# Turning x one step sooner, and the gate work of the second strip in other groups

### Which function is being tuned?

```python
def rms_norm(x, g):
    y = xf * lax.rsqrt(jnp.mean(xf * xf, axis=-1, keepdims=True) + EPS)
    return y * g

h = rms_norm(x, mix_norm_g[i])
z = h @ w_in[i]
mq, mk, mv, mo, mi, mf, fq, fk, fv, ff = jnp.split(z, split_points, axis=-1)
ig = mi + mlstm_gate_bias[i, :MLSTM_HEADS]
lf = jax.nn.log_sigmoid(mf + mlstm_gate_bias[i, MLSTM_HEADS:])
logf = jax.nn.log_sigmoid(ff + fox_f_bias[i])     # both logs are summed along the sequence
...
c_act = jax.nn.silu(c)                            # conditioning of the second block
mod = c_act @ w_mod[l] + b_mod[l]
```

### What does the change do?

TensorE turns the second quarter of x ahead of the first group, the third after group 0 and the fourth after group 2 (they were turned after groups 0, 2 and 4). ScalarE and VectorE scale the third and the fourth quarter beside groups 0 and 2 instead of 2 and 4. In the second strip the gate block moves from behind group 4 to behind group 2, the gate sums and logs from group 5 to 4, the scans from 6 to 5, and the activation of the conditioning vector from 6 to 2, now ahead of the logs.

```diff
--- before.py
+++ after.py
@@ -718,8 +718,8 @@
 
             def in1_norm(n, j):
 
-                if (n, j) in ((0, 2), (0, 4)):
-                    x_hi(2 + (j - 2) // 2)
+                if (n, j) in ((0, 0), (0, 2)):
+                    x_hi(2 + j // 2)
                 if (n, j) in ((0, 3), (0, 4)):
                     k = j - 3
                     for t in range(2):
@@ -731,11 +731,11 @@
                 if (n, j) == (1, 0):
                     wait("gate_loaded", 16)
                     gate_hi(g_raw, GATES)
-                if (n, j) == (1, 6):
-                    wait("par_loaded", 16)
+                if (n, j) == (1, 2):
                     wait("c_loaded", 16)
                     nc.scalar.activation(c_row[:, :], c_row[:, :], ACT.Silu).then_inc(S["cact_made"], 1)
-                if (n, j) == (1, 5):
+                if (n, j) == (1, 4):
+                    wait("par_loaded", 16)
                     gate_half(spare("in1a", 1), GATES)
                     wait("gate_sum")
                     log_sigmoid_parts(mix[0:GATES, 72, :], mix[0:GATES, 73, :], "gate_ln")
@@ -1254,8 +1254,8 @@
 
             def in1_norm(n, j):
 
-                if (n, j) in ((0, 2), (0, 4)):
-                    scaled_lo(x_turned(2 + (j - 2) // 2), "mix_norm_g", 2 + (j - 2) // 2)
+                if (n, j) in ((0, 0), (0, 2)):
+                    scaled_lo(x_turned(2 + j // 2), "mix_norm_g", 2 + j // 2)
                 if (n, j) == (0, 4):
                     wait("row_sq", 2)
                     whole_mean(IN1, 2)
@@ -1280,7 +1280,7 @@
                     steps.do(V.tensor_tensor(g, g, in1_rstd[0:GATES, :], ALU.mult))
                     V.tensor_scalar(g, g, par[0:GATES, N_PAR:N_PAR + 1], None, ALU.add).then_inc(S["gate_sum"], 1)
                     steps.mark(V.memset(mix[0:GATES, 74, :], 1.0))
-                if (n, j) == (1, 6):
+                if (n, j) == (1, 5):
                     wait("gate_sum")
                     wait("gate_ln")
                     log_f = mix[0:GATES, 73, :]
@@ -1873,11 +1873,12 @@
             turn_x(0)
             for _ in range(10):
                 M(PS[:, 0, 0:P], ones[:, :], ident[:, :], start=True, stop=True)
+            turn_x(1)
 
             def in1_norm(n, j):
                 ps = spare("in1a", n)
-                if n == 0 and j in (0, 2, 4):
-                    turn_x(1 + j // 2)
+                if n == 0 and j in (0, 2):
+                    turn_x(2 + j // 2)
                 if (n, j) == (0, 1):
                     wait("consts", 2)
                 if (n, j) == (0, 6):
@@ -1887,7 +1888,7 @@
                     ins.then_inc(S["rstd_spread"], 1)
                 if (n, j) == (0, 7):
                     wait("rstd_copied")
-                if (n, j) == (1, 4):
+                if (n, j) == (1, 2):
                     pe.wait_ge(evac_done, layers["in1a"].n0 + 3)
                     gate_block(ps, GATES)
                 if (n, j) == (1, 7):
```

### What did one profiled run look like?

How to read it: one execution, slowest core, us unless ns; L and a number is a source line. 1 busy time by engine, 2 the same in 40 slices (tenths; PEclk the granted TensorE clock), 3 DMA queues, 4 the chain that set the end, 5 groups by cost and what they waited for, 6 DMA issues and landing times.

```text
span 2481.0 us, 35240 instructions
## 1 busy us (share of the span) xinstructions
PE 2445.1 (99%) x12982; PEld 2096.7 (85%) x12982; DVE 1763.5 (71%) x2366; ACT 1159.3 (47%) x1291; POOL 123.3 (5%) x230
## 2 busy tenths in 40 slices
PE   8999999999999999999999999999999999999998
PEld 7788888888888888888887888887888888888887
DVE  5588777688888888677755767777677777775444
ACT  5454445544444444444455445455544444444443
POOL 0000000000000000011101100000000000000000
PEclk9999999999999999999999999999999999999999
DMA  7688775588888888799866555678566666666665
GB/s 251 188 263 253 237 231 191 168 280 276 288 276 280 283 271 288 255 309 311 282 194 147 172 161 161 177 237 238 173 186 191 186 186 187 186 187 198 199 191 165
DMA packets 265297, 552.27 MB, mean 223 GB/s; under 512 B 21352, under 2 KB 22656, under 8 KB 265072
## 3 DMA queue, kind: packets, MB, share of 16 engines
q1 hardware_dynamic: 229344, 442.55, 56.8%
q0 software_dynamic: 28096, 102.82, 13.2%
q10 hardware_dynamic: 7760, 5.56, 0.9%
HBM read 548.73 MB, written 2.14 MB: 222 GB/s over the span
## 4 chain that ended last, share of the span: by engine, by line
PE 91%; DVE 4%; DMA 2%; ACT 1%; issue 1%; DVEq 0%; POOLq 0%; POOL 0%; ACTq 0%
PE PS L1794 37%; PE PS L1799 19%; PE PS L1773 11%; PE PS L1775 11%; PE PS L1774 11%; DMA mod_w<-in_w_mod_rows 1%; DVE w_lo L1086 1%; DMA w_raw<-in_w_in 1%; DVE mod_w L1066 1%; PE PS L2077 1%; ACT w_hi L563 0%; PE PS L1824 0%; PE PS L1845 0%; PE PS L1852 0%; PE PS L1947 0%
## 5 line engine op out<-in xcount | busy, mean ns | idle before, releaser
L563 ACT ACTIVATE w_hi<-w_raw 128x1024 fp32r<-128x1024 f32 x832 | 880.5, 1059 | 1137.0 <-PE PS L1799 650.7
L1086 DVE TENSOR_TENSOR w_lo<-w_raw,w_hi 128x1024 fp32r<-128x1024 f32 x832 | 1015.9, 1224 | 549.0 <-ACT w_hi L563 535.8
L1794 PE MATMUL PS<-xs,w_hi 128*128 128x512 f32 x4096 | 1114.4, 396 | 9.5 <-DVE w_lo L1252 4.1
L1794 PEld LDWEIGHTS PS<-xs,w_hi 128*128 128x128 f32 x4096 | 706.0, 189 | 109.9 <-issue 11.3
L1799 PEld LDWEIGHTS PS<-xs,w_lo 128*128 128x128 f32 x4096 | 620.8, 189 | 81.8
L1799 PE MATMUL PS<-xs,w_lo 128*128 128x256 f32 x4096 | 642.5, 281 | 0.0
L1773 PE MATMUL PS<-w_hi,hs 128*128 128x512 f32 x704 | 274.1, 389 | 0.0
L1775 PE MATMUL PS<-w_hi,hs 128*128 128x512 f32 x704 | 273.9, 389 | 0.0
L1774 PE MATMUL PS<-w_lo,hs 128*128 128x512 f32 x704 | 273.9, 389 | 0.0
L1066 DVE SCALAR_TENSOR_TENSOR mod_w<-mod_w,c_row 128x1024 f32<-128x1024 f32 x192 | 234.0, 1219 | 19.0 <-DMA mod_w<-in_w_mod_rows 18.7
L1773 PE MATMUL PS<-w_hi,xs 128*128 128x512 f32 x448 | 178.1, 398 | 9.7 <-DVE mix L1147 5.0
(11 more groups left out here) (296 smaller groups left out, 1322.2 us busy)
## 6 DMA issues: line engine op xcount, KB each, us to landing
w_raw<-in_w_up SPq DMA_DIRECT2D x352, 512.0 KB, 4.6
w_raw<-in_w_in SPq DMA_DIRECT2D x208, 512.0 KB, 4.3
mod_w<-in_w_mod_rows POOLq DMA_DIRECT2D x192, 512.0 KB, 6.3
w_raw<-in_w_down SPq DMA_DIRECT2D x176, 512.0 KB, 4.6
w_raw<-in_w_out SPq DMA_DIRECT2D x64, 512.0 KB, 4.6
w_raw<-in_w_ple_gate SPq DMA_DIRECT2D x32, 512.0 KB, 4.5
xr<-in_x SPq DMA_DIRECT2D x4, 512.0 KB, 8.7
w_raw<-in_w_ple_proj SPq DMA_DIRECT2D x4, 512.0 KB, 4.8
```

The source lines that it names most:

```text
L563: nc.scalar.activation(w_hi[:, slot, :, :], w_raw[:, slot, :, :], ACT.Copy).then_inc(hi_made, 1)
L1086: V.tensor_tensor(w_lo[:, slot, :, :], w_raw[:, slot, :, :], w_hi[:, slot, :, :].bitcast(F32), ALU.subtract).then_inc(lo_made, 1)
L1794: ins = M(PS[:, bank + b, :], w_hi[:, slot, k, b * P:(b + 1) * P], x(c), start=begin, stop=end)
```

### How long did it take before?

| what | before |
|---|---|
| median of three runs | 2481.47 us (2480.33 to 2482.94) |
| profiled execution | 2482.57 us, its span 2481.0 us |
| TensorE matmul busy | 2445.1 us, 99% |
| VectorE busy | 1763.5 us, 71% |
| ScalarE busy | 1159.3 us, 47% |
| chain that ended last | PE 91%, DVE 4%, DMA 2%, ACT 1%, issue 1% |
| waits of PE in the first 130 us | 5.0 us on `mix` (once), 4.1 us on `w_lo` (2), 3.6 us on `xs` (2), 1.6 us on `ident` (once) |

### What did the forecast say?

The preparation of x holds TensorE in the first strip; afterwards TensorE is nearly all of the chain. Savings of 7.7 us less about 1 us for the diagonal, with nothing from the gate half, were summed to 6.5: 2475 us, between 2472 and 2479.

### Did it help?

New time over old: 0.9966, so close to no change.

The changed kernel took 2473.55 us (median of six runs, 2471.42 to 2475.42) beside 2482.12 us of the kernel before: ratio 0.9966, 95% interval 0.9955 to 0.9977, that is 8.4 us less, between 5.7 and 11.2 (8.6 us between the two medians).

What follows compares the result with a forecast made beforehand.

Steps and rivals of the forecast that it cites:

- The three waits of the first strip go: First strip, ahead of groups 2, 4 and 6: 5.3 us of waits go, group 4's slow stretch gives about 1.4 back.
- 6 to 7 had been forecast: End of the first strip: 6 to 7 us sooner, from 7.7 us saved against a new diagonal wait.
- A new wait of about 1 us: First strip: squares of x on ScalarE gain less than TensorE, so the diagonal comes about 1 us late.
- The second quarter did land late: First strip: the feared late second quarter of x holds group 0; part of the slower case, some 2487 us, chance 0.05.
- All three waits come from the third quarter's scaling: First strip: that scaling on ScalarE, behind a late weight group's split, causes waits of 1.73, 2.92 and 0.64 us.
- The sum held: Whole kernel: the terms together save 6.5 us, nearly all from the first strip.
- a new wait of 1.1 us: Second strip, gate block: group 2's matmuls end at 54.0 us, the low gate weights are ready at 55.1.
- the eviction of the second strip keeps its distance from the strip's start: Second strip: its eviction ends the 4.96 us wait at an unchanged distance, so the gate half brings nothing.
- what it feared of GpSimd's loads: First strip: loads released sooner starve the weight groups and the clock falls; part of the slower case, some 2487 us, 0.05.
- The clock's fall behind that wait stays: Behind the 4.96 us wait for the second strip's eviction: the clock still falls, so no gain is counted there.

Runs made afterwards that it cites:

- the two runs with the filled wait: Kernel before with small matmuls put on TensorE into the wait for the second strip's eviction: 36 took 2483.7 us beside 2483.3, 20 took 2481.03 beside 2483.8.

### Why the prediction came out, and where a step failed

The prediction said 2475 us (2472 to 2479) and faster; the kernel took 2473.55 us, 8.6 us below the 2482.12 of the kernel before.

**The main cause** is that the second quarter of x is turned ahead of the first weight group of the first strip instead of behind it. With that one turn moved alone the kernel took 2477.26 us beside 2483.3 (ratio 0.9974, 0.9965 to 0.9983); with all turns and scalings of x moved and the gate work left in place the ratio was 0.9973, with the whole change 0.9966. A strip of weights comes in eight groups through a ring of four buffers, and a buffer is free for the next group when ScalarE and VectorE have split its content. Before, the scaling of that quarter stood ahead of the splits of weight groups 2 and 3 on ScalarE and VectorE, so two of the four buffers of the weight ring came free only at 20.4 us and later, and the DMA queues moved nothing for 3.75 us between 17 and 22 us. The weights of group 6 therefore landed only at 25.7 us, ScalarE scaled the third quarter of x behind their split, and TensorE waited for that quarter until 30.09. With the turn moved, no slice of the queues is empty there, and the first strip, from its first matmul to the copy with which ScalarE ends it, takes 27.2 us instead of 33.6 (26.3 with the whole change).

Point by point:

- *The three waits of the first strip go, and the clock's fall in it with them.* Right. The waits of 1.73, 2.92 and 0.64 us ahead of groups 2, 4 and 6 are gone, and the granted clock is 1.00 throughout the strip, which is 7.3 us shorter; 6 to 7 had been forecast. A new wait of about 1 us had been estimated for the diagonal matrix with the norm's factors, for want of the squares of x; it is 1.13. The second quarter did land late, as the prediction feared, but the wait of 0.67 us for it did not hold the first group (12.04 us against 12.03).
- *All three waits come from the third quarter's scaling, which stands on ScalarE behind the split of a weight group still on its way.* This is the step that failed as a cause. The place was read correctly from the timeline for the wait ahead of group 4, but the weight group's lateness was taken as given, and it was the second quarter's late turn that made it late. The wait ahead of group 2 was misread: it comes from the second quarter's scaling on VectorE, ahead of the split that TensorE waits for. With the third and fourth quarter moved alone the kernel took 2481.31 us beside 2483.8 (ratio 0.9994, 0.9985 to 1.0003): the wait ahead of group 4 went, and one of 2.38 us came at the diagonal with a fall of the clock. With the second quarter alone moved, the wait ahead of group 4 fell from 2.92 to 0.78 us. The sum held because the change moves all three quarters.
- *The gate block, moved ahead by two groups, meets a new wait of 1.1 us, and the eviction of the second strip keeps its distance from the strip's start.* Right: the wait is 1.24 us, and with the gate work moved alone the distance from the end of the first strip to the end of the wait for that eviction is 38.12 us, against 38.36. In the changed kernel it is 38.82; 0.45 us of that is a wait at the head of the second strip for the norm's factor, which VectorE copies late. The prediction had not put that into its sum, but it is a small form of what it feared of GpSimd's loads: with them in flight a weight group took 12.0 us to land (issued at 24.00) where one had taken 5.3 before the change without them, though no run separates the two; and VectorE's split of it (37.12) stands ahead of the copy (38.26).
- *The clock's fall behind that wait stays.* Wrong. The wait shrank from 4.96 to 3.29 us, since TensorE arrives later at an end that hardly moved, and behind the shorter one the granted clock stayed at 1.00, the level of 2.4 GHz, where before it was 0.50, the level of 1.2 GHz, for 4.5 us. The stretch from there to the first matmul of the fourth strip went from 23.29 to 20.83 us. Filling the long wait with 20 small matmuls in the kernel before gives the same 20.83 us and 2.5 us of the time (ratio 0.9990, 0.9981 to 0.9999), so the fall is what the idle time costs. In the traces this term, counted as nothing, is most of what the forecast of 6.5 us fell short; in the timed runs 6.5 lies within the interval of 5.7 to 11.2. That the shorter wait would leave the clock up is known only from two traces, and nothing in them says why 3.29 us did not bring it down.

The terms add up in the trace: 7.33 us from the first strip, 0.46 lost to the later distance, 2.46 from the clock, 9.33 us at the first matmul of the fourth strip. The whole profiled pair differs by 10.5 us and the medians by 8.6; the rest lies in the spread of single executions and was not followed.

On the clock, the Trainium skill says on its page "TensorE: Matmul & The Clock Gate", section "What's actually happening", that the engine's low rate is the default and that activity is what releases it. The filled wait agrees: the same wait with matmuls in it left the granted clock at 1.00.

On the way of reading, the Trainium skill's page "Perfetto Trace Analysis", section "Optimization Strategy", tells one to find the gaps on the engine that matters, find what blocks it, and make that dependency start sooner. The case agrees, with one addition that the runs show: the blocker next to the gap (the third quarter's scaling, no measurable gain when moved together with the fourth) was not the one to move, but the turn of the second quarter, several steps back along the chain (6.5 us).

What stays open: whether the gate moves by themselves gain. In the trace they shorten the way to the fourth strip by 2.3 us; timed alone they gave a ratio of 0.9996, with an interval of 0.9987 to 1.0004 that holds both nothing and 2.3 us.

### What carries over to other kernels?

When the matmul engine waits in a stretch where the DMA queues have slices of zero, do not look for bandwidth first: follow the chain back to the instruction that kept a ring buffer from being given back. Here it was the turn of one quarter of x, 1 us of transposes, that stood behind a group of matmuls instead of ahead of it. Here it paid to issue the work that feeds two in-order engines before the work that does not need it; moving only the later pieces mostly shifted the wait. A wait of TensorE should be priced with the slow stretch behind it: here 5 us of idle time cost 1.4 to 2.5 us more, depending on the trace, and moving the gate work, which shortened the wait but hardly moved its end, spared that in both traces that have it, though timed alone its gain could not be told from nothing.

### What did the runs show of the hardware that was not expected?

The length of an idle stretch alone did not tell whether the clock falls. Behind the wait for the second strip's eviction it fell to 0.50 in all four traces where that wait was 4.96 or 4.97 us (the kernel before, all of x moved alone, the second quarter alone, the third and fourth quarter alone), but the slow stretch was of different length: the way to the fourth strip was 22.19 to 23.29 us against 20.83 at full clock. Behind 3.29 us it did not fall in the two traces that had such a wait. Yet in one of these two, with the gate work moved alone, it had fallen to 0.50 in the first strip (31.5 to 34.2 us) behind a wait of 3.20 us, and in the kernel before it fell there (31.6 to 34.2 us) behind a wait of only 2.92. In the two runs with the filled wait, which comes much later, a wait of 2.44 us ahead of group 0 was followed by matmuls at the slow rate (1.75 and 1.83 us for four instead of 1.16, granted 0.56 and 0.53 over the first 2.6 and 2.7 us), and in the run with the third and fourth quarter alone a wait of the same 2.44 us was not (1.17 us, granted 1.00), though the three kernels have the same instructions up to that point.
